# Squares of q and k: four wide operations and one reduction in place of sixteen narrow ones with accumulators

## The edit

The sixteen Square operations of a pair, each with its own accumulator, become four of 512 columns without accumulator. The squares stay in `junk` (2048 columns), and one VectorE reduction sums them per head into `qkss`, ahead of the means. A semaphore for the squares is added.

```diff
@@ pair_squares (ScalarE) @@
                 act.wait_ge(qk_out, j + 1)
                 for t in range(NT):
-                    for s in range(4):
-                        ins = act.activation(junk[:, (4 * t + s) * P:(4 * t + s + 1) * P], qk[:, t, s, :],
-                                             ACT.Square, scale=rstd[:, t:t + 1],
-                                             accum_out=qkss[:, t, s:s + 1])
-                ins.then_inc(qkss_ready, 1)
+                    ins = act.activation(junk[:, t * 4 * P:(t + 1) * 4 * P].rearrange("p (s d) -> p s d", s=4),
+                                         qk[:, t, :, :], ACT.Square, scale=rstd[:, t:t + 1])
+                ins.then_inc(qksq_ready, 1)
@@ pair_means (VectorE) @@
             def pair_means(j):
 
+                dve.wait_ge(qksq_ready, j + 1)
+                dve.tensor_reduce(qkss[:, :, :], junk.rearrange("p (t s d) -> p t s d", t=NT, s=4), AX.X, ALU.add)\
+                    .then_inc(qkss_ready, 1)
                 dve.wait_ge(qkss_ready, j + 1)
                 dve.tensor_scalar(qkms[:, :, :], qkss[:, :, :], 1.0 / HD, EPS, ALU.mult, ALU.add)\
                     .then_inc(qkms_ready, 1)
```

More of the change, by code:

```diff
@@ L304, in build_trunk @@
         v_b = sem("v_b")
+        qksq_ready = sem("qksq_ready")
         qkss_ready = sem("qkss_ready")
```

## What the kernel has to compute

```python
def rms_norm(x, g):
    xf = x.astype(jnp.float32)
    y = xf * lax.rsqrt(jnp.mean(xf * xf, axis=-1, keepdims=True) + EPS)
    return (y * g.astype(jnp.float32)).astype(x.dtype)

def forgetting_attention_layer(x, norm_g, w_in, f_bias, q_norm_g, k_norm_g, w_out):
    h = rms_norm(x, norm_g)
    proj = h @ w_in
    q, k, v, z, f_logit = jnp.split(proj, [...], axis=-1)
    q = rms_norm(q.reshape(b, s, B_HEADS, B_HEAD_DIM), q_norm_g)
    k = rms_norm(k.reshape(b, s, B_HEADS, B_HEAD_DIM), k_norm_g)
    ...   # 16 heads of 128 columns, 512 rows: causal softmax(q.k + forget terms) @ v
    return (out * jax.nn.silu(z)) @ w_out
```

## The kernel as it stood

| | |
|---|---|
| three runs | 2454.65, 2455.08, 2457.2 us; median 2455.08 |
| profiled execution | 2457.2 us, span 2454.9 us |
| TensorE busy | 2359.7 us (96%) |
| VectorE busy | 1387.5 us (57%) |
| ScalarE busy | 982.0 us (40%) |
| GpSimd busy | 103.5 us (4%) |
| squares L848 | 128 operations of 387 ns and 128 reads of the accumulator of 187 ns |
| sixteen transposes L1180 | 3.67 us in the first pair (at 1534.95), 1.97 us in the pair at 1662.81 |

### Profiler output for the unedited kernel

How to read it: one execution, slowest core, us unless ns; L and a number is a source line. 1 busy time by engine, 2 the same in 40 slices (tenths; PEclk the granted TensorE clock), 3 DMA queues, 4 the chain that set the end, 5 groups by cost and what they waited for, 6 DMA issues and landing times.

```text
span 2454.9 us, 28706 instructions
## 1 busy us (share of the span) xinstructions
PE 2359.7 (96%) x10729; PEld 1929.1 (79%) x10729; DVE 1387.5 (57%) x1722; ACT 982.0 (40%) x1582; POOL 103.5 (4%) x130
## 2 busy tenths in 40 slices
PE   6899999999999999989999999999999999999988
PEld 4777787788887888868888867888888888888876
DVE  6788777877877787743223323344444444444446
ACT  6555545454444454542223233242323333333431
POOL 0011011000000000000000000000000000000000
PEclk9999999999999999989999999999999999999999
DMA  5577777776777677662222244323443443233423
GB/s 190 180 251 258 235 251 241 225 238 219 232 224 236 215 239 228 212 223 102 96 98 90 94 67 94 90 82 96 84 93 83 87 88 93 85 90 85 91 69 103
DMA packets 220796, 371.79 MB, mean 151 GB/s; under 512 B 17312, under 2 KB 86992, under 8 KB 220704
## 3 DMA queue, kind: packets, MB, share of 16 engines
q1 hardware_dynamic: 196848, 311.48, 43.1%
q0 software_dynamic: 9936, 33.86, 4.4%
q10 hardware_dynamic: 13920, 25.20, 2.7%
HBM read 324.30 MB, written 46.17 MB: 151 GB/s over the span
## 4 chain that ended last, share of the span: by engine, by line
PE 51%; issue 32%; DVE 9%; DMA 4%; ACT 3%; POOL 1%; SPq 0%; DVEq 0%; ACTq 0%; POOLq 0%
PE ps L949 10%; PE ps L951 10%; PE ps L950 10%; PE ps L1090 5%; PE ps L1092 5%; PE ps L1091 5%; DVE u_lo L1355 2%; DVE heads_mem L1661 1%; DMA t_rows<-t 1%; PE ps L1042 1%; DMA w_raw<-in_b_w_in_dram 1%; DVE raw L1341 1%; ACT u_hi L590 1%; POOL qkr L492 1%; DVE heads_mem L1674 1%
## 5 line engine op out<-in xcount | busy, mean ns | idle before, releaser
L1090 PE MATMUL ps<-w_hi,yhl 128*128 128x512 f32 x1472 | 583.0, 396 | 6.0 <-DVE w_lo L1544 5.5
L1092 PE MATMUL ps<-w_hi,yhl 128*128 128x512 f32 x1472 | 574.9, 391 | 0.0
L1091 PE MATMUL ps<-w_lo,yhl 128*128 128x512 f32 x1472 | 574.2, 390 | 0.0
L1544 DVE TENSOR_TENSOR w_lo<-w_raw,w_hi 128x512 fp32r<-128x512 f32 x448 | 301.6, 688 | 417.9 <-ACT w_hi L775 417.6
L590 ACT ACTIVATE u_hi<-raw 128x1536 fp32r<-128x1536 f32 (+1 forms) x192 | 326.8, 1702 | 471.2 <-PE ps L951 441.0
L775 ACT ACTIVATE w_hi<-w_raw 128x512 fp32r<-128x512 f32 x448 | 274.7, 630 | 574.6 <-PE ps L1092 525.3
L1355 DVE TENSOR_TENSOR u_lo<-raw,u_hi 128x1536 fp32r<-128x1536 f32 (+1 forms) x192 | 388.5, 2023 | 173.5 <-ACT u_hi L590 173.1
L949 PE MATMUL ps<-u_hi,x1h 128*128 128x512 f32 x768 | 307.3, 400 | 36.2 <-DVE u_lo L1355 19.0
L1090 PEld LDWEIGHTS ps<-w_hi,yhl 128*128 128x128 f32 x1472 | 277.4, 188 | 67.3 <-issue 12.0
L1092 PEld LDWEIGHTS ps<-w_hi,yhl 128*128 128x128 f32 x1472 | 277.0, 188 | 59.1
L1091 PEld LDWEIGHTS ps<-w_lo,yhl 128*128 128x128 f32 x1472 | 277.5, 188 | 55.2
(11 more groups left out here) (203 smaller groups left out, 2267.3 us busy)
## 6 DMA issues: line engine op xcount, KB each, us to landing
raw<-in_a_w_in_dram SPq DMA_DIRECT2D x280, 512.0 KB, 4.5
w_raw<-in_b_w_in_dram SPq DMA_DIRECT2D x256, 256.0 KB, 3.4
w_raw<-in_a_w_out_dram SPq DMA_DIRECT2D x128, 256.0 KB, 3.0
t_rows<-t ACTq DMA_DIRECT2D x96, 256.0 KB, 4.8
raw<-t_rows SPq DMA_DIRECT2D x96, 256.0 KB, 4.5
w_raw<-in_b_w_out_dram SPq DMA_DIRECT2D x64, 256.0 KB, 3.2
t<-yT_rows SPq DMA_DIRECT2D x28, 256.0 KB, 3.0
stage<-in_x_dram SPq DMA_DIRECT2D x8, 512.0 KB, 3.3
```

Source lines behind the costliest of these rows:

```text
L1090: pe.matmul(ps[S][:, t, :], a, w_hi[:, s, :], start=start, stop=False)
L1091: pe.matmul(ps[S][:, t, :], a, w_lo[:, s, :], start=False, stop=False)
L1092: mm = pe.matmul(ps[S][:, t, :], b, w_hi[:, s, :], start=False, stop=stop)
L1544: dve.tensor_tensor(w_lo[:, s, :], w_raw[:, s, :], w_hi[:, s, :].bitcast(F32), ALU.subtract).then_inc(lo_ready, 1)
```

## Measured

About level: a run takes 0.29% less time than it did.

The changed kernel takes 2450.55 us (median of 8 runs, 2447.34 to 2453.24), the kernel before 2457.06 us (8 runs, 2454.65 to 2460.6). The ratio on record, from all runs, is 0.9971, with an interval of 0.9962 to 0.9979: 7.1 us less, 5.2 to 9.3 (the two medians are 6.5 us apart, which lies inside). The forecast was 2442.5 us, with a range of 2439.5 to 2448; the measured time lies above it.

A forecast was written before the change was run, and what follows sets the result against it. TensorE was taken to bound the stage, stopping once per head pair for normalised q and k. 7.6 + 1.7 + 2.8 = 12.1 us, taken as 12.6 with longer stops, gave 2455.1 - 12.6 = 2442.5 us, range 2439.5 to 2448.

The forecast's parts named there:

- The chain: Squares, mean, GpSimd power, normalising and turn, once per head pair ahead of TensorE: 4.6 us to the mean, 1.7 shorter per pair.
- The squares: ScalarE's four 512-column operations per pair: some 2.2 us, from two such operations taking 1.14 with starts 0.51 apart.
- The reduction over 2048 columns: VectorE's sum of the squares, ahead of the mean: 2.3 us at 1.04 ns a column.
- the six stops: TensorE's six later waits for normalised q and k, about 1.27 us each, vanish: 7.6 us.
- stops being 0.15 us longer each than they look: TensorE's stops, measured from the issue slot rather than the modelled end, are 0.15 us larger: about 1 us in all.
- The first pair's clock: Granted clock at 0.50 after TensorE's first stop cost about 2.8 us; most of this was expected back.
- The last pair: The last head pair turns much later and gains nothing.
- The rival, that sixteen short segments cost sixteen reductions: VectorE's sum costs sixteen 0.29 us reductions, 4.6 us; chain grows 0.5 us a pair, kernel 2459 us; slower 0.03.
- the first: TensorE's first and longest wait for normalised q and k, 3.4 us, falls by 1.7 us.

## Review

### Why the prediction was right in its direction and wrong in its size

The prediction was that TensorE stops once per pair of heads for the scaled q and k, that a shorter chain ahead of it takes those stops away, and that the time falls by 12.6 us to 2442.5. It fell by 7.1 us (5.2 to 9.3), to 2450.55.

**What sets the outcome.** TensorE's stop is 1.0 us shorter in each pair of heads: 1.26 to 0.26 us in six pairs, 3.36 to 2.38 in the first, and 1.92 to 0.89 at another wait in the eighth. That is 8.0 us. With the sum of the squares done twice each of the first seven stops grew by 2.2 us, the six small ones to about 2.46, and the kernel took 15 us more than the changed one, though ScalarE did nothing more. So the chain sets the time, not ScalarE's own load.

**The direction, and the chain that carries it,** were right: squares, mean, power, scaling and transposes are one chain, and its length comes through almost one for one up to the last pair.

**The chain was forecast to shorten by 1.7 us; it shortened by 1.0.** Two terms were off.
- The squares were put at 2.2 us from two weight splits of the same width that took 1.14 us together. Four squares took 2.55 us, about 0.62 us apart; the splits start 0.51 apart. With 4.91 us from the first square to the mean, where 4.6 was forecast, 0.3 us was lost here. The reduction over 2048 columns was forecast at 2.3 us and took 2.29.
- GpSimd's power was taken as it stood, 2.93 us. It took 3.32. The prediction said that the weight split on VectorE would follow earlier, and gave that no cost. It moved from 0.27 us behind the power's start to 0.16 us ahead of it, because ScalarE makes the high half that it needs while VectorE sums. With the split held back to 0.78 us behind the start, the power took 2.93 us again, the six stops vanished and the kernel took 2444.83 us, 0.9937 of before.

The Trainium skill, page "SBUF — State Buffer", section "Who interferes with whom", says that a VectorE operation with both inputs in SBUF contends with a GpSimd operation that reads SBUF, and that whichever starts first blocks the other. The traces agree in direction for the one order: the power took 0.39 us longer when the split started first, which is less than the 0.53 us that the split still ran. In the other order the split behind the power's start still took 0.69 us, so nothing here shows it held up for the power's 2.93 us.

**So the six stops did not vanish.** With 1.7 us they would have, for 7.6 us; 0.26 us was left of each, and they gave 6.0. The prediction also put about 1 us on the stops being 0.15 us longer each than they look; its own sum, 12.1 and then 12.6, has only half of that. With the split held back six stops of 1.6 us in all vanished and their pairs got 2.2 us shorter, so about 0.1 us a stop is there, but only where a stop goes away altogether. In the changed kernel none did.

**The first pair's clock was forecast to come back, 2.8 us; little did.** The argument was that stops of 1.27 us left the clock at 1.00 and the remaining stop would be 1.7 us. It was 2.38, and the clock was at 0.50 again, for less time; about 1.1 us came back. With the first stop at 1.99 us (the weight split held back) and at 1.52 us (a sum behind each square) the clock stayed at 1.00. It's not the length of a stop alone: with the sum done twice, the clock stayed up behind six stops of 2.46 to 2.50 us.

**The last pair was forecast to gain nothing;** it gained 1.0 us. Its transposes are late enough, but VectorE scales q and k ahead of a head's logits there, and TensorE waited for the probabilities made from them: 1.92 us before, 0.89 after, 2.32 with the sum done twice, and nothing with a sum behind each square.

**The rival, that sixteen short segments cost sixteen reductions,** did not come: 2.29 us in all.

**The sum, term by term.** The forecast was 7.6 us from the six stops, 1.7 from the first, 2.8 from the clock, 0.5 from stops longer than they look and nothing from the last pair. In the two profiled executions these came to 6.0, 1.0, 1.1, 0 and 1.0, which is 9.1 us. Against that stand 0.5 us ahead of the first squares and 3.2 us behind the last pair's wait, which leaves the spans' 5.5 us but for rounding. The starting point was low as well: 2455.1 us was the median of three runs, and eight have 2457.06. That is 2.0 of the 8.0 us between the forecast and the measured time.

**What remains open.** The runs of either kernel spread over 6 us. In the two profiled executions 3.2 us of the difference is the clock near the end, which fell behind stops of 2.83 and 2.24 us in the changed kernel and behind neither in the one before. With the weight split held back it fell behind the 2.24 us and not behind the 2.83, so the length doesn't decide it; what does wasn't tried. Nothing shows that the change makes this worse: the mean granted clock was 0.9908 over the eight runs of the changed kernel and 0.9905 over 19 runs of the kernel before. Nor was it tried why the squares lie 0.11 us further apart than the weight splits; the squares take a scale per partition from SBUF, and the weight splits take none.

### What to carry to other kernels

When work is moved from one engine of a chain to another, look at what the first one now releases earlier: here ScalarE was done with the weights' high half while VectorE summed, and so VectorE's weight split started 0.4 us earlier relative to GpSimd's short operation, which then took 0.39 us longer on the critical chain. Trading accumulators for a separate sum loses on its own (+1.2 us a pair here); it pays only because it allows wide operations, which went from 4.79 to 2.55 us. And a chain is shortened further by overlapping its links: with a sum behind each square in place of one behind all four, the kernel ran at 0.9927 of before, not 0.9971.

### What was unexpected of the hardware

- A GpSimd power on 128x16 values took 3.32 us when a VectorE subtraction with two SBUF inputs of 512 columns had begun 0.16 us before it, and 2.93 us when that began 0.27 or 0.78 us behind its start.
- Sixteen squares of 128 columns took 4.79 us without accumulators and 6.27 us with them, about 0.09 us for each accumulator read; four of 512 columns took 2.55 us. From 0.293 and 0.62 us apart, a column costs 0.85 ns and an operation 0.18 us. The Trainium skill, page "ScalarE: Activation LUTs", section "Rules for kernel authors", has about 0.83 ns an element, which agrees.
- The granted clock fell to 0.50 behind stops of 2.38, 3.36 and 4.53 us in the first pair and stayed at 1.00 behind six stops of 2.46 to 2.50 us in later ones. Late in the kernel there is a stop of 2.83 and one of 2.24 us: the clock fell behind both in the changed kernel, behind neither in the kernel before, and behind the second alone with the weight split held back.
